# The first two modulation chunks of a transformer layer, loaded and turned block by block

### Which function is being tuned?

```python
def _trunk_layer(x, c, pos, mixer, w_ada, b_ada, w_in, ...):
    mod = (jax.nn.silu(c) @ w_ada + b_ada).reshape(B, 6, 1, D_MODEL)   # D_MODEL = 1024
    sh1, sc1, g1, sh2, sc2, g2 = [mod[:, i] for i in range(6)]
    h = x * (1 + sc1) + sh1
    qa, ka, va, qb, kb, vb, ga, gb = jnp.split(h @ w_in, W_IN_SPLITS, axis=-1)
    ...
    x = _layer_norm(ALPHA * x + g1 * (merged @ w_o), ln1_g, ln1_b)
    h2 = x * (1 + sc2) + sh2
    up, gt = jnp.split(h2 @ w_up, 2, axis=-1)
    f = (jax.nn.silu(gt) * up) @ w_down
    x = _layer_norm(ALPHA * x + g2 * f, ln2_g, ln2_b)
```

### What does the change do?

Each of chunks 0 and 1 now holds 128 columns of shift and the same 128 columns of scale, that is all that one channel block needs, and is loaded by two transfers. Each is copied, turned, summed and added by itself (`..._single`), and its block of the tokens is modulated by itself. The first contraction step stands in TensorE's program around the product of chunk 1 instead of behind chunk 2; the later steps are each placed earlier against the chunk products too. The load of the first `w_in` chunk is issued ahead of chunk 1. Two dummy matmul groups (`keep_warm(1)`) fall away. The counts that other engines wait for go up by one.

```diff
@@ load_start
+            if q < N_SINGLE:
+                both_cols = dst.rearrange("p k n -> p (k n)").rearrange("p (k s n) -> p k s n", k=KT, s=2)
+                for a in range(2):
+                    cols = w_ada_v[:, :, D * a + 128 * q:D * a + 128 * q + 128]
+                    sp.dma_start(both_cols[:, :, a, :], cols).then_inc(start_in[ADA_BUF[q]], 16)
+                return
@@ SyncE
+        load_first(0)
         load_start(1)
-        load_first(0)
         load_start(2)
@@ TensorE
+    def ada_turn_single(pe, q):
+        pe.wait_ge(ada_row, q + 1)
+        for hh in range(2 * q, 2 * q + 2):
+            mm = nc.tensor.transpose(psum[:, ADA_BANK[0], 128 * hh:128 * hh + 128], rowbuf[:, 0, 128 * hh:128 * hh + 128], ident)
+        mm.then_inc(ada_turned, 1)
@@ ada_first
+        if q == 1:
+            pe.wait_ge(ada_mod, 1)
@@ TensorE's program
         ada_first(pe, 0)
         keep_warm(2)
         pe.wait_ge(rows_ready, 1)
+        ada_turn_single(pe, 0)
         turn_x()
         keep_warm(2)
+        first_mm(pe, 0, 0, 3)
         ada_first(pe, 1)
-        keep_warm(1)
-        ada_turn(pe, 0)
+        first_mm(pe, 0, 3, FIRST_N)
+        ada_turn_single(pe, 1)
         ada_first(pe, 2)
-        keep_warm(1)
-        first_mm(pe, 0)
+        first_mm(pe, 1, 0, 3)
         ada_first(pe, 3)
-        first_mm(pe, 1, 0, 3)
+        first_mm(pe, 1, 3, FIRST_N)
         ada_turn(pe, 1)
-        first_mm(pe, 1, 3, FIRST_N)
         ada_first(pe, 4)
+        first_mm(pe, 2)
         ada_first(pe, 5)
-        first_mm(pe, 2, 0, 3)
+        first_mm(pe, 3, 0, 3)
         ada_turn(pe, 2)
-        first_mm(pe, 2, 3, FIRST_N)
+        first_mm(pe, 3, 3, FIRST_N)
         ada_first(pe, 6)
-        first_mm(pe, 3)
+        first_mm(pe, 4)
         ada_first(pe, 7)
-        first_mm(pe, 4, 0, 3)
+        first_mm(pe, 5, 0, 3)
         ada_turn(pe, 3)
-        first_mm(pe, 4, 3, FIRST_N)
-        for k in range(5, KT):
+        first_mm(pe, 5, 3, FIRST_N)
+        for k in range(6, KT):
             first_mm(pe, k)
@@ ScalarE
+        def ada_rows_single(q):
+            act.wait_ge(ada_used, q + 1)
+            nc.scalar.activation(rowbuf[:, 0, 256 * q:256 * q + 256], psum[:, ADA_BANK[0], 256 * q:256 * q + 256],
+                                 ACT.Copy).then_inc(ada_row, 1)
+
+        ada_rows_single(0)
         for j in range(2):
             act.wait_ge(turned_x, j + 1)
             nc.scalar.activation(xT[:, 4 * j:4 * j + 4, 0:128], ...).then_inc(x_ready_act, 1)
-        for p in range(4):
+        hi_static(act, 0)
+        h_leading(0)
+        hi_static(act, 1)
+        ada_rows_single(1)
+        h_leading(1)
+        for p in range(1, 4):
@@ VectorE
+        def ada_add_single(q):
+            dve.wait_ge(ada_turned, q + 1)
+            by_group = psum[:, ADA_BANK[0], 256 * q:256 * q + 256].rearrange("p (s k c) -> p s c k", s=2, k=4)[:, :, 0:9, :]
+            summed = mod_t[:, 2 * q:2 * q + 2, :]
+            link(V.tensor_reduce(summed, by_group, mybir.AxisListType.X, ALU.add))
+            V.tensor_tensor(mod[:, 0:16, :].rearrange("p (s m) c -> p s m c", s=2)[:, :, q, :], summed,
+                            lnp[:, 0:16].rearrange("p (s m) -> p s m", s=2)[:, :, q:q + 1].broadcast_to([128, 2, 9]),
+                            ALU.add).then_inc(ada_mod, 1)
+        def modulate_single(k):
+            dve.wait_ge(ada_mod, k + 1)
+            modulate_samples(qkvg, xT, k, 0, 1, 1)
+            modulate_prompt(qkvg, xT, k, 0, 1, h_ready)
+
+        ada_add_single(0)
         for j in range(2):
             dve.wait_ge(turned_x, j + 3)
...
         dve.wait_ge(x_ready_dve, 3)
-        for p in range(4):
+        modulate_single(0)
+        lo_static(dve, 0)
+        rest_of(qkvg, 0, h_hi, h_lo)
+        lo_static(dve, 1)
+        ada_add_single(1)
+        modulate_single(1)
+        rest_of(qkvg, 1, h_hi, h_lo)
+        for p in range(1, 4):
```

More of the change, by code:

```diff
@@ L41 @@
 N_ADA0 = 8
+N_SINGLE = 2
 N_ADA_MIX = 12
@@ L758, in unit_mm, with start_need @@
         mm.then_inc(half_used, 1)
+    def start_need(q):
+        return 16 * sum(2 if p < N_SINGLE else 1 for p in range(q + 1) if ADA_BUF[p] == ADA_BUF[q])
     def ada_mm(pe, q, src, arrived, need):
@@ L764, in ada_mm @@
         if a == 0 and i >= 2:
-            pe.wait_ge(ada_mod, i - 1)
+            pe.wait_ge(ada_mod, i)
         for kk in range(4):
@@ L773, in ada_first @@
         i, a, src = q // 2, q % 2, ada_s[ADA_BUF[q]][:].rearrange("p k n -> p (k n)")
-        pe.wait_ge(start_in[ADA_BUF[q]], 16 * ADA_BUF[:q + 1].count(ADA_BUF[q]))
+        pe.wait_ge(start_in[ADA_BUF[q]], start_need(q))
         if a == 0 and i >= 2:
-            pe.wait_ge(ada_mod, i - 1)
+            pe.wait_ge(ada_mod, i)
+        if q == 1:
+            pe.wait_ge(ada_mod, 1)
         for kk in range(KT):
@@ L782, in ada_start @@
     def ada_start(pe, q):
-        ada_mm(pe, q, ada_s[ADA_BUF[q]], start_in[ADA_BUF[q]], 16 * ADA_BUF[:q + 1].count(ADA_BUF[q]))
+        ada_mm(pe, q, ada_s[ADA_BUF[q]], start_in[ADA_BUF[q]], start_need(q))
     def ada_ring(pe, n):
@@ L788, in ada_turn @@
     def ada_turn(pe, i):
-        pe.wait_ge(ada_row, i + 1)
+        pe.wait_ge(ada_row, i + 2)
         for hh in range(4):
             mm = nc.tensor.transpose(psum[:, ADA_BANK[i], 128 * hh:128 * hh + 128], rowbuf[:, i % 2, 128 * hh:128 * hh + 128], ident)
+        mm.then_inc(ada_turned, 1)
[3 more added lines that the diff above has]
+            mm = nc.tensor.transpose(psum[:, ADA_BANK[0], 128 * hh:128 * hh + 128], rowbuf[:, 0, 128 * hh:128 * hh + 128], ident)
         mm.then_inc(ada_turned, 1)
@@ L904, in _ @@
                 nc.tensor.transpose(psum[0:SAMPLE, bank, 256:384], qkvg[:, blk, PROMPT:TOK], ident).then_inc(tok_turned, 1)
-        pe.wait_ge(ada_mod, 10)
+        pe.wait_ge(ada_mod, 11)
         def keys_turn(i):
@@ L1253, in _ @@
                 if hcol == 1 and kk == 0:
-                    pe.wait_ge(ada_mod, 12)
+                    pe.wait_ge(ada_mod, 13)
                 for m in range(4):
@@ L1543, in ada_add @@
             j = i
-            dve.wait_ge(ada_turned, i + 1)
+            dve.wait_ge(ada_turned, i + 2)
             by_group = psum[:, ADA_BANK[i], :].rearrange("p (h k c) -> p h c k", h=4, k=4)[:, :, 0:9, :]
@@ L1555, in ada_add, with modulate_samples @@
                             lnp[:, 4 * j:4 * j + 4].unsqueeze(2).broadcast_to([128, 4, 9]), ALU.add).then_inc(ada_mod, 1)
[L1557 to L1561, removed]
+        def ada_add_single(q):
[6 more added lines that the diff above has]
+                            ALU.add).then_inc(ada_mod, 1)
+        def modulate_samples(dst, src, k, sh, sc, n=2):
+            by_b = lambda i: mod[:, 8 * i + k:8 * i + k + n, 1:9].unsqueeze(3).broadcast_to([128, n, DEC_B, DEC_T])
+            d4 = dst[:, k:k + n, PROMPT:TOK].rearrange("p k (b t) -> p k b t", t=DEC_T)
+            s4 = src[:, k:k + n, PROMPT:TOK].rearrange("p k (b t) -> p k b t", t=DEC_T)
             link(V.tensor_tensor(d4, s4, by_b(sc), ALU.mult))
@@ L1573, in modulate_pair @@
         def modulate_pair(p):
-            dve.wait_ge(ada_mod, p + 1)
+            dve.wait_ge(ada_mod, p + 2)
             modulate_samples(qkvg, xT, 2 * p, 0, 1)
@@ L1594, in _ @@
             modulate_pair(p)
-            if p == 0:
-                lo_static(dve, 0)
             rest_of(qkvg, 2 * p, h_hi, h_lo)
-            if p == 0:
-                lo_static(dve, 1)
             rest_of(qkvg, 2 * p + 1, h_hi, h_lo)
@@ L1676, in _ @@
             if i == 9:
-                dve.wait_ge(ada_mod, 10)
+                dve.wait_ge(ada_mod, 11)
                 gain, bias = (lnp[:, c:c + 8].unsqueeze(2).broadcast_to([128, 8, 9]) for c in (48, 56))
@@ L1906, in second @@
                 residual(4 * hcol + m, 4 * hcol + m, 5, z2_ready)
-        dve.wait_ge(ada_mod, 12)
+        dve.wait_ge(ada_mod, 13)
         for nb in range(H_DOWN, H_DOWN + 11):
```

### Where does the old version spend its time?

The page is one execution under the profiler, slowest core; times in us unless marked ns, Lnnn a source line. Parts: engine busy times, 40 slices in busy tenths (PEclk is TensorE's granted clock), DMA queues, the critical chain, the costliest instruction groups (busy, mean ns, idle before and its releaser), DMA issues.

```text
span 527.6 us, 10081 instructions
## 1 busy us (share of the span) xinstructions
PE 504.2 (96%) x3932; PEld 460.5 (87%) x3932; DVE 293.8 (56%) x564; ACT 223.6 (42%) x370; POOL 94.0 (18%) x137
## 2 busy tenths in 40 slices
PE   5899899999999999998899799999999999999997
PEld 3678788888778998888898499998999999999996
DVE  0555776758435543556775866543644454466344
ACT  1434433325436453547336454563444443333312
POOL 2000211127800000001450509631011100000000
PEclk9999999999999999999899999999999999999999
DMA  8999996595996820832745716599777745364102
GB/s 264 393 393 391 381 393 247 170 376 194 329 304 195 266 81 32 271 115 69 255 145 160 238 43 201 163 373 312 283 259 257 259 175 171 106 222 160 41 0 91
DMA packets 85437, 115.80 MB, mean 219 GB/s; under 512 B 3785, under 2 KB 67465, under 8 KB 84884
## 3 DMA queue, kind: packets, MB, share of 16 engines
q1 hardware_dynamic: 83572, 102.76, 57.6%
q0 software_dynamic: 1824, 12.47, 6.5%
HBM read 111.94 MB, written 13.57 MB: 238 GB/s over the span
## 4 chain that ended last, share of the span: by engine, by line
PE 72%; DMA 10%; SPq 6%; ACT 4%; DVE 3%; issue 2%; POOL 1%; ACTq 0%; DVEq 0%; POOLq 0%
PE psum L746 20%; PE psum L748 19%; PE psum L747 19%; DMA raw<-in_w_in 4%; DMA raw<-in_w_up 3%; PE psum L919 2%; SPq L581 2%; SPq L563 2%; PE psum L1039 2%; DMA ada_s<-in_w_ada 2%; ACT w_hi L494 2%; PE psum L992 1%; PE psum L767 1%; PE psum L1025 1%; PE psum L983 1%
## 5 line engine op out<-in xcount | busy, mean ns | idle before, releaser
L499 DVE TENSOR_TENSOR w_lo<-raw,w_hi 128x1024 fp32r<-128x1024 f32 (+1 forms) x120 | 146.5, 1224 | 152.1 <-ACT w_hi L494 151.9
L746 PE MATMUL psum<-act_hi,w_hi 128*128 128x288 f32 x736 | 223.2, 303 | 7.3 <-DVE act_lo L1842 3.3
L747 PE MATMUL psum<-act_lo,w_hi 128*128 128x288 f32 x736 | 218.5, 297 | 0.0
L748 PE MATMUL psum<-act_hi,w_lo 128*128 128x288 f32 x736 | 217.8, 296 | 0.0
L494 ACT ACTIVATE w_hi<-raw 128x1024 fp32r<-128x1024 f32 (+1 forms) x120 | 124.1, 1040 | 106.4 <-PE psum L748 84.5
L746 PEld LDWEIGHTS psum<-act_hi,w_hi 128*128 128x128 f32 x736 | 139.3, 189 | 20.7 <-issue 13.0
L748 PEld LDWEIGHTS psum<-act_hi,w_lo 128*128 128x128 f32 x736 | 139.9, 190 | 0.0
L747 PEld LDWEIGHTS psum<-act_lo,w_hi 128*128 128x128 f32 x736 | 139.7, 190 | 0.1
L746 PE MATMUL psum<-f_hi,w_hi 128*128 128x288 f32 x176 | 52.4, 298 | 0.6 <-DVE f_t L1880 0.6
L747 PE MATMUL psum<-f_lo,w_hi 128*128 128x288 f32 x176 | 51.9, 295 | 0.0
L748 PE MATMUL psum<-f_hi,w_lo 128*128 128x288 f32 x176 | 51.8, 294 | 0.0
(11 more groups left out here) (213 smaller groups left out, 582.3 us busy)
## 6 DMA issues: line engine op xcount, KB each, us to landing
ada_s<-in_w_ada SPq DMA_DIRECT2D x22, 1024.0 KB, 10.0
raw<-in_w_up SPq DMA_DIRECT2D x22, 1024.0 KB, 5.6
raw<-in_w_in SPq DMA_DIRECT2D x17, 1024.0 KB, 10.0
raw<-in_w_down SPq DMA_DIRECT2D x10, 1024.0 KB, 5.0
out<-in_cache_kv_a POOLq DMA_DIRECT2D x16, 504.0 KB, 6.8
raw<-in_w_o SPq DMA_DIRECT2D x4, 1024.0 KB, 6.2
raw<-in_w_in SPq DMA_DIRECT2D x4, 768.0 KB, 11.1
kvin<-in_cache_kv_a SPq DMA_DIRECT2D x8, 256.0 KB, 3.8
```

The source lines that it names most:

```text
L499: nc.vector.tensor_tensor(part(w_lo, slot4, by_rows), raw_half(rslot, hh, by_rows), part(w_hi, slot4, by_rows).bitcast(F32), ALU.subtract) ...
L746: nc.tensor.matmul(out, hi_l, hi_r, start=start, stop=False, skip_group_check=True)
L747: nc.tensor.matmul(out, hi_l, lo_r, start=False, stop=False, skip_group_check=True)
L748: return nc.tensor.matmul(out, lo_l, hi_r, start=False, stop=stop, skip_group_check=True)
```

### How long did it take before?

| | |
|---|---|
| time, median of 3 runs | 531.41 us (530.88 to 532.31) |
| profiled execution, its own time | 529.26 us |
| its span in the trace | 527.6 us |
| TensorE busy (matmul) | 504.2 us, 96% |
| VectorE busy | 293.8 us, 56% |
| ScalarE busy | 223.6 us, 42% |
| moved from HBM / to HBM | 111.94 MB / 13.57 MB |
| mean granted TensorE clock | 0.993 |

### Faster or slower?

Change in run time: +1.4%.

| | before | changed |
|---|---|---|
| time, median (fastest to slowest) | 531.14 us (528.46 to 532.31), 4 runs | 538.01 us (537.04 to 539.73), 4 runs |
| ratio, 95% interval | | 1.0145 (1.0106 to 1.0183) |
| same kernels, later series | 530.87 us (529.68 to 534.35), 11 runs | 536.8 us (534.36 to 542.04), 8 runs |
| ratio, 95% interval | | 1.0102 (1.0053 to 1.0150) |
| profiled execution, its span | 529.26 us, 527.6 us | 537.04 us, 535.3 us |

Among the runs of the first four experiments, two of the 31 of the kernel before and one of ten with the waits filled lie over 1.5% above the fastest of their kernel; medians and ranges include them, ratios do not.

The account below looks back on a forecast made before the run. Transfers at 387 to 392 GB/s were taken to set the kernel's start from 5 to 55 us, the end moving with the second mixing chunk's landing. 531.4 + 0.4 us for short pieces gave 531.8 us, range 530.5 to 533.6 us.

Parts of the forecast that it names:

- the early first step: First contraction step, begun at 22.06 us before: it can start near 18.3 us, 3.7 us earlier.
- the wait of 1.53 us: TensorE's wait for ScalarE's row copy, after 54.2 us: widened by what is left; caps a gain near 1.5 us.
- both give-backs: About 3 us given back at the second step, the rest at the fourth chunk pair, whose data came at 34.17 us.
- the landing of the second mixing chunk: ScalarE's data wait ending at 53.23 us: the end moves with it, and it stays, the bytes ahead being the same.
- The 0.4 us for short pieces: Two 1 MB loads in 512-byte pieces: 0.4 us more on 5.4 us, going straight to the end.
- the strongest slower case named: Short pieces move at two thirds of the rate: landing 2.7 us later, 534.1 us; slower by over 0.3% had chance 0.20.
- The 8% behind the 0.4 us: Estimated extra time for the two 1 MB loads in 512-byte pieces, which take 5.4 us at 390 GB/s.

Follow-up runs that it names:

- the first four experiments: Old step order in the changed kernel, 531.9 us; in the kernel before, new order alone, 535.16 us, short pieces alone, 530.5 us; changed kernel with dummy matmuls, 536.88 us.

### Why was the prediction wrong?

The prediction was no change that can be measured, 531.8 us, from 530.5 to 533.6 us. The changed kernel took 538.01 us, and 536.8 us in a later series. "Head" stands for the time up to the mixing phase, the nine chunks of `w_in` behind the first product; "turn" for TensorE's transposition of a pair's copied shift and scale. Point by point:

- **The main cause, which it missed, is TensorE's new order of the later contraction steps** (step k of the first product with `w_in` needs channel block k of the modulated tokens). Each pair of channel blocks goes through a serial path (turn of the rows on TensorE, sum and bias and modulation on VectorE, the leading part `act_hi` on ScalarE, the remainder `act_lo` on VectorE) before its contraction step can start. The path took 3.1, 4.4 and 3.6 us from the turn in the changed kernel, longer at steps 4 and 6 because VectorE makes two or one weight remainders (1.83 and 0.96 us) before the sum. Before, TensorE's program left it 3.7, 6.9 and 4.0 us at steps 2, 4 and 6 (turns at 26.90, 31.90 and 40.05 us, steps at 30.61, 38.76 and 44.07 us; 0.5 us of the 6.9 us is a wait for data). The new order gives it 1.6, 2.8 and 1.8 us (turns at 27.80, 35.89 and 45.28 us, TensorE free at 29.40, 38.69 and 47.07 us), so TensorE stands 1.65, 1.76 and 1.90 us, besides 1.49 us at step 1. Shown from both sides: with the old order of steps put back into the changed kernel it took 531.9 us, ratio 1.0019 (0.9983 to 1.0054) to the kernel before; with the new order alone in the kernel before it took 535.16 us, ratio 1.0069 (1.0031 to 1.0106), with the same three waits.
- **The step of the prediction that failed** is the one that said the 3.7 us of the early first step are given back at the second step and at the fourth chunk pair, and that what is left widens the wait of 1.53 us. It priced the move of step 0 and of step 1 only. As far as they go, both give-backs came about: step 0 began 4.5 us earlier and step 1 only 1.5 us earlier, 3.0 us given back; and with the old order of steps put back, the rest went at the product of chunk 6, which waited 0.52 us for its data and began at 34.65 against 34.17 us. But the diff moves every later step closer to its turn as well, and the program order of three turns and three steps was never laid against the path from a turn to its remainder: the prediction put this at nothing without a reason, and it measured 1.65 + 1.76 + 1.90 = 5.3 us of waits. The head ended 6.5 us later (mixing phase from 55.45 instead of 48.93 us).
- **That the landing of the second mixing chunk sets the end was right for the kernel before, and only there.** It held as a slack of 1.53 us. With the old order put back the landing came 0.52 us later and the turn behind it 0.53 us later. In the changed kernel TensorE reaches that turn at 60.61 us, 4.84 us after the time before (55.77 us), and waits for nothing there, so the landing no longer sets its start.
- **The early first step came about as forecast** (17.59 us, forecast 18.3 us; that it came 0.7 us sooner still is luck, for the wait for the tokens ended at 12.07 instead of 12.73 us in that trace) and was worth nothing: with it and the old order the mixing phase began at 49.43 us, against 48.93 us, and the kernel took 531.9 us.
- **The 0.4 us for short pieces were not there, and nor was the strongest slower case named,** loads at two thirds of the rate. The 8% behind the 0.4 us had no row or run under it. With 512-byte pieces alone the kernel took 530.5 us, ratio 0.9989 (0.9954 to 1.0025), and the landing stayed (53.05 against 53.23 us).
- **A lower clock adds to the waits, at a place that no run pins down.** TensorE, idle 1.90 us before step 6, went to 1.2 GHz from 49.97 to 53.28 us, which cost 1.5 us; in a second trace of the same kernel the same happened at about 18.5 to 22 us instead. The Trainium skill, page "TensorE: Matmul & The Clock Gate", section "Wait — 56ns, not 53.3ns?", has matmuls start N ÷ 1.2 GHz apart at the lower clock; that gives 0.24 us for 288 columns, and the trace agrees with 0.24 us. The waits alone do not bring it down each time: the new order alone had the same three waits and no low clock in the head. With dummy matmuls in the waits there was none either, and the head from step 0 on was 1.3 us shorter, but one trace does not show that the filling did it.

The accounts of the first trace: idle time up to the mixing phase rose from 8.35 to 14.10 us (the gaps of both timelines added), 5.75 us; the clock took 1.5 us; two dummy matmul groups of 0.70 us each are gone, 1.4 us less. That makes 5.8 of the 6.5 us; 0.7 us stay unassigned, and idle time that counts from modelled ends of matmuls is good to a few tenths only. At the turn in the mixing phase 4.84 us are left, for the old wait took 1.53 us and is gone. At the end of the span the difference is 7.7 us; the 2.9 us that came later lie near 125 to 150 us (1.0 us), in a low clock at about 248 to 252 us (1.5 us) and in small waits.

Whether they belong to the change is open. A trace with the old order put back was 0.53 us behind at 56 us and 4.4 us behind at 244 us, and the median was still that of the kernel before. But a low clock of 3 us or more between about 245 and 255 us stands in all four traces that have the new order of steps (both of the changed kernel, the order alone, the waits filled) and in none of the three others (before, old order put back, short pieces), and no run says why.

Open too: why the whole change costs 1.0 to 1.5% and its order alone 0.7%. The whole change has one wait more, at step 1 (1.49 us), and more low clock. An estimate from each run's span and mean granted clock (span times what the clock lacks to 1.00, averaged over the runs that enter the ratios) gives 5.1 us of low clock for the kernel before, 6.0 us for the order alone and 7.8 to 8.0 us for the two series of the whole change, each good to about 1 us or less. By it some 2 us of the 2.7 to 3.4 us between the mean times of the order alone and the whole change are clock. Such a figure is an upper bound, since a low clock ahead of a wait costs less or nothing: with the waits filled it is 5.5 us, 2.4 us less than in the later series of the whole change, but the mean time was only 1.3 us less. Filling the waits gave a ratio of 1.0089 (1.0052 to 1.0126), not clearly less than 1.0102 (1.0053 to 1.0150).

### What carries over to other kernels?

When a diff reorders an interleaved program, write down for every producer the time from its start to its consumer in the in-order engine's program, and lay it against the serial path through the other engines. A step that starts earlier gains nothing if the later ones lose their cover: here three steps went from 3.7, 6.9 and 4.0 us of cover to 1.6, 2.8 and 1.8 us, on paths of 3.1, 4.4 and 3.6 us. Look also at what the other engines do on that path before the work that is waited for: up to 1.83 us of it were weight remainders that VectorE's program places ahead of the sum; no run moved them. A wait behind a landing is slack of its own size only (1.53 us here), and a larger loss upstream passes through it.

### What did the runs show of the hardware?

- After idle times of 1.5 to 1.9 us amid shorter work, TensorE's clock fell to 1.2 GHz for about 3.3 us, but not in the same place in two traces of one kernel (50 to 53 us, and 18.5 to 22 us), while the waits themselves repeated within 0.02 us. With the new order of steps alone and the same three waits (1.66, 1.75 and 1.89 us) it did not fall in the first 60 us at all.
- 2 MB loaded in pieces of 512 instead of 1,024 bytes, amid transfers at 361 to 386 GB/s (10 to 20 us), delayed nothing (53.05 against 53.23 us).
